# Up weights of expert pairs five to fifteen requested from ScalarE's queue instead of SyncE's

### What does this kernel compute?

```
hg = einsum('nd,edf->nef', t, w_gate)
hu = einsum('nd,edf->nef', t, w_up)
a  = silu(hg) * hu * comb[:, :, None]
y  = einsum('nef,efd->nd', a, w_down)
```

### Which lines change?

Teams 4 to 14 no longer get their up weights from SyncE. ScalarE asks for them, with the new function `load_ups`, directly behind raising `gate_up_used` for team n (n from 1 to 11, for team n + 3), and in front of its silu of team n. The destinations, the sizes and the semaphores that count the arrivals are the same. SyncE asks for the gate weights and the down weights as before. The teams 3 and 15, and everything of the first three, are untouched. The other branch got the same treatment and isn't taken.

```
             def load_gate_up(e, kinds=(0, 1)):
-                for g in range(2):
+                for g in kinds:
...
                     for e in (2 * team, 2 * team + 1):
-                        load_gate_up(e)
+                        load_gate_up(e, (0,))
...
+            def load_ups(team):
+                for e in (2 * team, 2 * team + 1):
+                    there = arrived[e % HOMES]
+                    if e % HOMES < SLOTS:
+                        act.dma_start(ring[:, e % HOMES, KT * FE:2 * KT * FE], up_d[:, e, :]).then_inc(there, 16)
+                    elif e % HOMES == SLOTS:
+                        act.dma_start(hs[:, 1].rearrange("p k t -> p (k t)"), up_d[:, e, :]).then_inc(there, 16)
+                    else:
+                        act.dma_start(tok[:, 1, :], up_d[:, e, 0:D]).then_inc(there, 16)
+                        act.dma_start(far_gate_up[:, 1].rearrange("p k n -> p (k n)"), up_d[:, e, D:2 * D]).then_inc(there, 16)
+            def loads_ups_behind(team):
+                return 0 < team < TEAMS - 1 - HOMES // 2
             def team_act(n, u, fast):
                 act.wait_ge(gu_done, n + 1)
                 if fast:
                     act.sem_inc(gate_up_used, 1)
+                    if loads_ups_behind(n):
+                        load_ups(n + HOMES // 2)
                 act.wait_ge(act_ready, n + 1)
                 act.activation(act_g, ps[:, 0, 0:FE], ACT.Silu).then_inc(silu_done, 1)
```

More of the change, by code:

```diff
@@ L579, in load_quarter, with load_gate_up @@
                 sp.dma_start(dst, src[:, e, D:2 * D] if far else src[:, e, 0:D]).then_inc(arrived[SLOTS + 1], 16)
-            def load_gate_up(e):
-                for g in range(2):
+            def load_gate_up(e, kinds=(0, 1)):
+                for g in kinds:
                     if e % HOMES <= SLOTS:
@@ L1868, in take_gathered @@
                                    ).then_inc(gather_taken_a, 1)
+            up_d = w_up[0].rearrange("e (p k) f -> p e (k f)", k=KT)
+            def load_ups(team):
[10 more added lines that the diff above has]
+                return 0 < team < TEAMS - 1 - HOMES // 2
             def team_act(n, u, fast):
@@ L2046, in _ @@
                 take_gathered()
-                with act.Fori(0, TEAMS * WINDOWS) as i:
-                    team_act(i, 0, False)
+                for team in range(TEAMS):
+                    with act.Fori(0, WINDOWS) as i:
+                        team_act(i + team * WINDOWS, 0, False)
+                    if loads_ups_behind(team):
+                        act.wait_ge(gate_up_used, team + 2)
+                        load_ups(team + HOMES // 2)
                 second_block()
```

### Where does the old version spend its time?

The page is one execution under the profiler, slowest core; times in us unless marked ns, Lnnn a source line. Parts: engine busy times, 40 slices in busy tenths (PEclk is TensorE's granted clock), DMA queues, the critical chain, the costliest instruction groups (busy, mean ns, idle before and its releaser), DMA issues.

```text
span 764.9 us, 9772 instructions
## 1 busy us (share of the span) xinstructions
PE 733.6 (96%) x3889; PEld 487.0 (64%) x3889; DVE 349.6 (46%) x798; ACT 187.5 (25%) x411; POOL 59.1 (8%) x69
## 2 busy tenths in 40 slices
PE   6999999998989999999989999999999999999996
PEld 4677778786534434343334886788888888885442
DVE  2125666764731211121121876364276556567445
ACT  5014323532511111111011338122221111111002
POOL 3034664000000000000001000000000000000000
PEclk9999999999999999999999999999999999999999
DMA  9998995856599999999999963123453645442401
GB/s 340 342 332 259 397 344 209 343 203 258 205 353 416 416 414 416 418 413 415 418 409 375 370 236 111 33 79 111 141 189 128 204 141 189 151 180 111 165 28 58
DMA packets 78250, 197.27 MB, mean 258 GB/s; under 512 B 3343, under 2 KB 38520, under 8 KB 72312
## 3 DMA queue, kind: packets, MB, share of 16 engines
q1 hardware_dynamic: 77248, 195.37, 67.9%
q0 software_dynamic: 288, 0.41, 0.3%
q10 hardware_dynamic: 664, 0.80, 0.3%
HBM read 195.33 MB, written 1.05 MB: 257 GB/s over the span
## 4 chain that ended last, share of the span: by engine, by line
PE 76%; SPq 10%; DMA 7%; DVE 4%; ACT 1%; issue 1%; POOL 1%; DVEq 0%; ACTq 0%
PE ps L1496 17%; PE ps L1212 10%; PE ps L777 9%; PE ps L1557 9%; PE ps L1288 5%; PE ps L903 4%; PE ps L1128 4%; SPq L573 4%; PE ps L914 2%; DMA arena<-in_w_up 2%; DMA ring<-in_w_ada 2%; SPq L579 2%; PE ps L1090 2%; PE ps L1100 2%; DMA ring<-in_w_in 2%; PE ps L1297 2%
## 5 line engine op out<-in xcount | busy, mean ns | idle before, releaser
L1212 PE MATMUL ps<-ring,arena 128*64 128x512 f32 x352 | 77.6, 593 | 3.6 <-DMA ring<-in_w_up 3.0
L903 PE MATMUL ps<-hs,ring 128*128 128x256 f32 (+1 forms) x288 | 66.2, 384 | 1.0 <-DMA ring<-in_w_in 1.0
L903 PEld LDWEIGHTS ps<-hs,ring 128*128 128x128 f32 (+1 forms) x288 | 52.7, 187 | 12.9 <-issue 3.9
L1212 PEld LDWEIGHTS ps<-ring,arena 128*64 128x64 f32 x352 | 26.3, 137 | 53.0 <-issue 53.0
L2836 DVE SCALAR_TENSOR_TENSOR arena<-arena,own_rows,ps 128x256 f32<-128x256 f32 x16 | 7.7, 480 | 107.7 <-ACT arena L1876 107.7
L777 PE MATMUL ps<-hs,ring 128*128 128x256 f32 x240 | 53.3, 381 | 0.3 <-PE ps L777 0.3
L777 PEld LDWEIGHTS ps<-hs,ring 128*128 128x128 f32 x240 | 45.2, 190 | 7.1 <-issue 0.9
L1496 PE MATMUL ps<-ring,hs 128*128 128x256 f32 x176 | 41.7, 380 | 0.9 <-DVE xT L2715 0.9
L1496 PE MATMUL ps<-ring,mixT 128*128 128x256 f32 x176 | 41.7, 380 | 0.0
L1496 PE MATMUL ps<-arena,mixT 128*128 128x256 f32 x176 | 41.6, 379 | 0.0
L1288 PE MATMUL ps<-ring,arena 128*64 128x512 f32 x176 | 40.2, 598 | 1.0 <-issue 0.5
(11 more groups left out here) (480 smaller groups left out, 1215.1 us busy)
## 6 DMA issues: line engine op xcount, KB each, us to landing
ring<-in_w_down SPq DMA_DIRECT2D x23, 1024.0 KB, 17.8
ring<-in_w_gate_up SPq DMA_DIRECT2D x22, 1024.0 KB, 7.1
ring<-in_w_gate SPq DMA_DIRECT2D x18, 1024.0 KB, 16.8
ring<-in_w_up SPq DMA_DIRECT2D x18, 1024.0 KB, 17.7
ring<-in_w_ada SPq DMA_DIRECT2D x5, 3072.0 KB, 14.6
ring<-in_w_down SPq DMA_DIRECT2D x5, 2048.0 KB, 8.0
ring<-in_w_in SPq DMA_DIRECT2D x9, 1024.0 KB, 17.1
ring<-in_w_ada SPq DMA_DIRECT2D x16, 512.0 KB, 9.3
```

The source lines that it names most:

```text
L903: last = pe.matmul(o[0:n, 0:L], lhsT=w[:, k, lo:lo + n], rhs=h[:, k, :], start=k == 0, stop=k == KT - 1)
L1212: last = pe.matmul(ps[WIN * h:WIN * (h + 1), 0, :].rearrange("p (g n) -> p g n", g=2), lhsT=xw[:, u, k, :], rhs=expert_gate_up(2 * n + h, ...
```

### How fast was the old version?

| what | us |
|---|---|
| median of 3 runs | 767.81 (767.33 to 768.34) |
| the profiled execution, its own time | 766.92 |
| its span in the trace | 764.9 |
| TensorE busy | 733.6 (96% of the span) |
| ScalarE busy | 187.5 (25%) |
| VectorE busy | 349.6 (46%) |
| `gate_up` of team 0 begins / of team 15 begins | 206.2 / 405.3 |

### What was expected?

TensorE was taken to bound the kernel first, the full DMA engines at the end. TensorE's path grows 10.3 us to team 12, putting team 14 at 397.0 against 392.26: 767.81 + 4.75 = 772.6 us, range 768.9 to 776.4.

### What happened to the run time?

Run time went up by 0.78%.

The changed kernel takes 773.34 us (median of 6 executions, 772.81 to 774.18) against 767.03 us for the kernel before (6 executions): 6.3 us or 0.78% slower, ratio 1.0078 with a 95% interval of 1.0068 to 1.0089. The forecast was 4.75 us more, and a time of 772.6 us in a range of 768.9 to 776.4.

The account below looks back on a forecast made before the run.

Parts of the forecast that it names:

- The price of a request: ScalarE in front of silu, teams 1 to 11: two requests hold it 0.81 us, three 1.28, together 10.8 us.
- The slack of the filler: Between gate_up and the turn: TensorE's filler hides 0.24 us in each of five even teams, 1.2 us in all.
- The cover: Weight waits at teams 12 to 14: the DMA limit costs 5.55 us at team 14, so TensorE may slow that much free.
- the sum of TensorE's path: TensorE up to team 12: 10.8 us of requests plus 0.7 before silu less 1.2 of slack, 10.3 us longer.
- The order of arrival: Ups overtake gates, so team 12's gates land between 367.0 and 372.1 us; by itself +0.6 to +5.7 us.
- hold and order replace each other: At teams 12 to 14 the cost of ScalarE's requests and that of later gates don't add up.
- the overtaking: In the DMA stream ups take about half while under way, landing 8 to 12 us after the request instead of 22.
- Faster: Rival: more bandwidth or gates keeping ahead removes the waits of teams 12 to 14; needs requests under 0.26 us; likely 765; chance 0.10.
- held: Rival: a full stream holds ScalarE as it does SyncE, 1 to 3 us more per team, 784 to 800 us; chance 0.08.
- Only the order: Rival: ScalarE's requests are cheap or hidden, only arrival order counts; +0.6 to +5.7 us, some 769.8; chance 0.12.

Follow-up runs that it names:

- e5: Kernel before, SyncE asking for all weights, plus 26 tiny unused ScalarE requests in front of silu, teams 1 to 11: 772.93 us against 767.54.
- e2: Changed kernel with only teams 1 to 6 asking for ups on ScalarE, SyncE for the rest: 768.01 us against 767.95 for the kernel before.
- e4: Changed kernel with the two requests of team 1 moved behind silu: 771.56 us against 767.95 for the kernel before.
- e8: The changed kernel run again, unaltered, beside the kernel before: 773.60 us against 767.60.
- e3: Changed kernel with only teams 7 to 11 asking for ups on ScalarE, in front of silu: 773.15 us against 767.95 for the kernel before.
- e1: Changed kernel with all 26 ScalarE requests moved behind the silu of the same team: 770.02 us against 767.95 for the kernel before.
- e7: Changed kernel with only teams 7 to 11 asking for ups on ScalarE, behind silu: 769.94 us against 767.54 for the kernel before.
- e9: Changed kernel with only teams 1 to 6 asking for ups on ScalarE, behind silu: 768.30 us against 767.60 for the kernel before.

### Why was the prediction right, and by how much it was off?

**The price of a request: right.** Forecast from SyncE's rows were 0.81 us for two and 1.28 for three; ScalarE's took 0.83 and 1.30 (team 5: 283.07 to 284.37), and e5 shows that the size, 8 bytes or 8 KiB per partition, doesn't matter.

**The slack of the filler: right.** Teams 2 to 11 of the changed kernel are longer by 0.66 to 1.35 us according to their number of requests and parity (team 9 has 0.17 us that the sum doesn't explain). Without the slow product, team 12 starts 373.43 - 360.84 - 0.44 - 1.70 = 10.45 us behind TensorE's own pace of before, forecast 10.3.

**The cover: right.** e2 shows it directly: 5.4 us of hold, no loss.

**TensorE's clock was left out of the sum, and that was the gap.** The step that was mis-sized is the sum of TensorE's path, 10.3 us at team 12: it measured 12.15, and 1.70 of the difference is the down product of team 1 at the lower clock. Added to 4.75 this gives 6.45; measured are 6.3 in the medians, and 6.60 at the start of team 14 in the profiled execution (7.04 less the 0.44 from before the stage). The time itself, 772.6 against 773.34, looks closer than the loss by luck: the forecast started from 767.81, the median of three runs, and six give 767.03. e4, which takes away two requests and with them the longer idle time, is 2.7 us faster than the changed kernel, more than the 0.87 of their hold. The clock rows of the profiled executions put the slow stretch (0.57 to 0.58 from 229 to 233 us) in the same place in the changed kernel, in e5 and in e8, and show none in e4. What sets it off is only partly settled: e2 has the same idle times in team 1 and kept the upper clock in its profiled execution, and seven of its eleven executions have a mean clock of 0.999.

**The order of arrival: the size right, the rule too simple.** The prediction said that hold and order replace each other. In the changed kernel this holds: e5 has the hold alone and starts every late team at the same time. The likely reason, not shown by a run of its own, is that eleven teams of hold give the DMA engines time to catch up before the gates are waited for. It is not a law: in e3, where TensorE comes to the wait with most of its pace, the hold behind the wait is added, and the loss is 5.2 us with fewer requests. The prediction also put the first wait at team 12; in e1, e3 and e7 the first long one was at team 10 or 11.

**Sharing of the DMA engines.** The DMA queues of the changed kernel, from 315 to 321 us, while both had work (packets, MB, share of the 16 engines), then from 311 to 322 and 322 to 324 us:

```profile
q10 hardware_dynamic: 213, 1.61, 64.6%
q1 hardware_dynamic: 209, 0.86, 35.7%
```

```profile
q10 hardware_dynamic: 268, 2.05, 44.7%
```

```profile
q10 hardware_dynamic: 20, 0.05, 6.3%
```

q10 is ScalarE's queue. The two carry nearly equal numbers of packets, 213 and 209, and since the ups come in packets of 7.6 KB on the mean (1.61 MB by 213) and what was in q1 in packets of 4.1 KB, the ups got not half of the stream, as the prediction took it, but nearly two thirds. It is the same from 345 to 350 us: 189 and 195 packets, 65.4% for q10. The two ups of team 10, asked for at 310.95, are 2.10 MB, and the last 20 packets went between 322 and 323 us, some 12 us after the request. That bears out the overtaking, at the upper end of the 8 to 12 us forecast. The total of 408 to 417 GB/s didn't move. The landing times that the list of requests gives for these lines (medians 14.5 to 20.2 us) can't be used: in each home, gates and ups count on one semaphore, so a row can't say whose transfer raised it last. The rule of the Trainium skill that several asking engines win no bandwidth (DMA: Bandwidth & Descriptors, "Issuing engines are not separate DMA queues") agrees with this and with e9.

**The rivals.** Faster is refuted by its own condition: a request costs 0.42 us on the mean, not under 0.26. ScalarE was never held: its longest request took 0.46 us. SyncE was: from 366.75 us one request held it for 2.29 us, and ScalarE's requests at 366.8 and 367.3, inside that time, took 0.46 and 0.45. (For this rival the prediction's upper figure doesn't follow from its own terms: 11 teams at 3 us more, on top of 772.6, are 805.6, not 800.) "Only the order" is what e1 measured, +2.1.

### What carries over to other kernels?

Asking for a transfer costs the asking engine's instruction stream some 0.4 us whatever its size, so on an engine that stands in a chain the requests belong behind the operation that others wait for; moving them behind silu was worth 4.2 of the 6.3 us here. A second queue lets its transfers overtake the first one's without more bandwidth: ask which of the weights are needed last before giving some of them a faster lane. Where a second limit covers a loss, compute how far the cover reaches and where along the stage it lies: e3 suggests that a loss behind the wait has none.

### What did the runs show of the hardware that was not expected?

TensorE's granted clock fell to the lower of its two levels (1.2 GHz) for a few microseconds behind idle times that are short: 1.38 and 0.52 us close together in team 1 (0.58 on the mean of 229 to 233 us), and single waits of 4.36 us (0.50 from 358 to 361 us in e3), 3.76 us (0.50 from 340 to 345 us in e7), 3.30 us in e1 and 2.16 us (0.50 from 393 to 396 us in e9). In team 1 and in e9 that cost 1.7 us each. It didn't come in every execution with the same idle times (e2), and single waits of 1.85 us, at team 14 of the kernel before, and of 1.41 us, in team 5 of the changed kernel, left the clock where it was. Two DMA queues with work carried nearly equal numbers of packets in the stretches above, so the queue with the larger packets got the larger share of the bytes. What a request costs the engine that asks, 0.34 to 0.46 us, was the same for 8 bytes and for 8 KiB per partition.
